# Two transformer blocks on one core: nine operand turns taken from TensorE, waits placed where operands are read, the end by token tile, and a 32-column forget gate

### What is the reference?

```python
def first_block(x, ...):
    a = rms_norm(h, mix_norm)
    q, k, v, f_logit = split(a @ w_in)          # 16 heads of 128, and 16 forget logits
    cum = cumsum(log_sigmoid(f_logit + b_f))
    h = h + causal_softmax(q k^T * scale + cum_q - cum_k) v @ w_out
    up = rms_norm(h, ffn_norm) @ w_up           # 2048 x 11264
    y = conv_b + sum of 3 taps over the tokens of up
    h = h + (silu(y_gate) * y_value) @ w_down   # 5632 x 2048

def second_block(x, ...):
    z = rms_norm_2(h, norm_mix_w) @ w_in
    y_a = hgrn2_scan(...) normed and gated; y_b = chunk_band_attention(...)
    merged = gate_a * (y_a @ w_branch_a) + gate_b * (y_b @ w_branch_b)
    h = h + merged @ w_out
    u = rms_norm_2(h, norm_mlp_w)
    h = h + square(relu(u @ w_up)) @ w_down     # 2048 x 8192 x 2048
    return rms_norm_2(h, norm_final_w)
```

### What was edited?

Nine of the turns (three chunks of the residual after R2, three merged chunks after R5, three of the residual after R6) leave TensorE: VectorE transposes 32 x 32 blocks, POOL sends them through DRAM, ScalarE and VectorE make the two parts from what comes back. The fourth chunk of each stage is still turned on TensorE. TensorE's waits for operands stand at slots 0, 2, 4 and 6, each for the chunk which that slot reads first. The order of OUT1 and the places of the last group's attention steps move by a slot. The forget gate takes hi and lo weights as one operand of 32 columns, in 2 x 16 matmuls, and the halves are added on VectorE. In the last chunk of the first feed-forward the steps of the gate come two slots earlier, and the last downs take other banks. The last two output chunks run all of token tile 0 before token tile 1, and each tile has its own norm, scale and writes of 256 KB.

```diff
-        D1_BANKS, D1_TURN, D1_LAST = [BK[2], BK[3], BK[2], BK[3]], [BK[0], BK[3], BK[0], BK[3]], [BK[0], BK[1], BK[0], BK[3]]
+        D1_BANKS, D1_TURN, D1_LAST = [BK[2], BK[3], BK[2], BK[3]], [BK[0], BK[3], BK[0], BK[3]], [BK[1], BK[0], BK[1], BK[3]]
...
+        BY_BLOCK = [TN_RES1 + m for m in range(3)] + [TN_MERGE + n for n in range(3)] + [TN_RES2 + n for n in range(3)]
...
-        OUT1 = ([(0, k) for k in range(6)] + [(1, k) for k in range(6)] + [(0, 6), (0, 7), (1, 6), (1, 7)]
+        OUT1 = ([(0, k) for k in range(6)] + [(1, k) for k in range(6)] + [(0, 6), (1, 6), (0, 7), (1, 7)]
                 + [(c, k) for c in (2, 3) for k in range(8)])
-        OUT1_END = [14, 16, 24, 32]
+        OUT1_END = [15, 16, 24, 32]
+        RES1_X, RES1_AT = [15, 18, 24], [21, 25]
...
-            at = {"mix": 5, "turn_p": 3, "score": 1, "turn_qk": 0} if last else \
-                 {"mix": 8, "turn_p": 5, "score": 3, "turn_qk": 1}
+            begun = (2, 4, 6, 8) if last else (3, 5, 7, 9)
+            after = {"mix": 4, "turn_p": 2, "score": 0, "turn_qk": -1} if last else \
+                    {"mix": 5, "turn_p": 2, "score": 0, "turn_qk": -2}
...
                     for kt in range(KT):
-                        pe.matmul(o, fw_hi[:, kt, :], A_hi[:, kt, :], start=kt == 0, stop=False)
-                        pe.matmul(o, fw_lo[:, kt, :], A_hi[:, kt, :], start=False, stop=False)
-                        m = pe.matmul(o, fw_hi[:, kt, :], A_lo[:, kt, :], start=False, stop=kt == KT - 1)
+                        pe.matmul(o, fw[:, kt, :], A_hi[:, kt, :], start=kt == 0, stop=False)
+                        m = pe.matmul(o, fw[:, kt, :], A_lo[:, kt, :], start=False, stop=kt == KT - 1)
...
-                for m in range(NCH - 1):
-                    if p == OUT1_END[m] + 2:
-                        pe.wait_ge(res1_out, m + 1)
-                        pe.wait_ge(mixed_lo, FOX_H)
-                        turn(chunk_of_resid(m), TN_RES1 + m)
...
-                if p == 12:
-                    pe.wait_ge(mixed_lo, FOX_H)
+                if p in (12, 14):
+                    pe.wait_ge(mixed_lo, FOX_H - (14 - p))
...
-            downs(R4 - 2, 0, D1_LAST, [(down1_out, 4 * (FFN1 - 1) - 1), None, (down1_out, 4 * (FFN1 - 1) + 1), (down1_out, 4 * (FFN1 - 1))], (gated, FFN1),
+            downs(R4 - 2, 0, D1_LAST, [None, (down1_out, 4 * (FFN1 - 1) - 1), (down1_out, 4 * (FFN1 - 1) + 1), (down1_out, 4 * (FFN1 - 1))], (gated, FFN1),
...
                 if p == 0:
-                    pe.wait_ge(down1_out, 4 * FFN1 - 1)
-                    pe.wait_ge(turn_dve, TN_DOWN1 + 3)
-                if p == 6:
-                    pe.wait_ge(turn_dve, TN_DOWN1 + 4)
+                    pe.wait_ge(down1_out, 4 * FFN1 - 2)
+                if p in (0, 2, 4, 6):
+                    pe.wait_ge(turn_dve, TN_DOWN1 + p // 2 + 1)
...
+            def last_downs():
+                H = NCH
+                pe.wait_ge(up2_lo, FFN2)
+                for q in range(H):
+                    gemm(R_END - 2, q, A_hi, A_lo, q % 2, D2_LAST[q // 2], q % 2 == 0, q % 2 == 1)
+                pe.wait_ge(down2_out, 4 * FFN2 - 3)
+                for t in range(TT):
+                    for q in range(H, 2 * NCH):
+                        if t == 0:
+                            pe.wait_ge(w_lo_ready, RING * (R_END - 2) + q + 1)
...
+                        if q % 2 == 1:
+                            m.then_inc(tile_done, 1)
...
+            def operand_back(n, src, hi, kt, g=None):
+                nth = BY_BLOCK.index(n)
+                act.wait_ge(half_back, 64 * (nth + 1))
+                if g is not None:
+                    for j in range(JT):
+                        v = src.rearrange("p (a j e) -> p j a e", a=4, j=JT)[:, j]
+                        m = act.activation(v, v, ACT.Copy, scale=gain[:, g + kt + j:g + kt + j + 1])
+                    chain.link(m)
+                act.activation(in_tokens(hi[:, kt:kt + JT, :]), from_quads(src), ACT.Copy).then_inc(turn_act, 1)
...
+                    if first and p == 1:
+                        operand_back(TN_RES1 + 2, res1_t[2], A_hi, 2 * JT, G_FFN)
...
-                    if last and p == 2 * SPC - 1:
-                        gate_step(0, i)
+                    if last and p >= 2 * SPC - 2:
+                        gate_step(p - 2 * SPC + 2, i)
...
-                gate_step(q + 1, FFN1 - 1)
+                gate_step(q + 3, FFN1 - 1)
...
+                if n in (1, 2) and s == 7:
+                    operand_back(TN_MERGE + n - 1, block_t, A_hi, (n - 1) * JT)
...
+            def half_blocks(n, x, src, ready):
+                nth = BY_BLOCK.index(n)
+                dve.wait_ge(*ready)
+                if nth:
+                    dve.wait_ge(half_sent, 16 * nth)
+                for t in range(TT):
+                    m = dve.transpose(block_columns(x, t), src(t).rearrange("p (j b q) -> p b j q", j=JT, b=4))
+                m.then_inc(half_block, 1)
...
+                if n and s == 0:
+                    half_blocks(TN_MERGE + n - 1, block_x, lambda t: stage_q[:, t * CW:(t + 1) * CW], (merged_out, n))
...
-                gate_step(q + 1, FFN1 - 1)
-                if q == 4:
+                gate_step(q + 3, FFN1 - 1)
+                if q == 3:
                     dve.wait_ge(turn_act, TN_VALUE + 1)
                     chain.link(conv_taps(FFN1 - 1, 1, 1, turn_ps, u_T))
                     conv_taps(FFN1 - 1, 1, 2, turn_ps, u_T).then_inc(turn_dve, 1)
-                if q == 5:
+                if q == 4:
                     dve.wait_ge(turn_dve, TN_VALUE + 1)
                     dve.tensor_tensor(u_T, u_T, g_T, ALU.mult).then_inc(product, 1)
+                if q == 5:
                     gated_low(FFN1 - 1, B_hi, B_lo)
...
+            split(R_END - 2, NCH)
+            gain_chunk(0)
+            gain_chunk(1)
+            add_tile(0, 2)
+            add_tile(0, 3)
+            gain_tile(0)
+            finish_tile(0)
+            add_tile(1, 2)
+            gain_tile(1)
+            add_tile(1, 3)
+            finish_tile(1)
...
+            def half_trip(n, x, dst, free):
+                nth = BY_BLOCK.index(n)
+                pool.wait_ge(half_block, nth + 1)
+                if nth > 1:
+                    pool.wait_ge(half_back, 64 * (nth - 1))
+                pool.dma_start((half_rows, turn_rows)[nth % 2], x).then_inc(half_sent, 16)
+                pool.wait_ge(half_sent, 16 * (nth + 1))
+                pool.wait_ge(*free)
+                for b in range(4):
+                    pool.dma_start(dst[32 * b:32 * (b + 1), :].rearrange("p (a e) -> p a e", a=4),
+                                   (half_by_quad, rows_by_quad)[nth % 2][b]).then_inc(half_back, 16)
...
-            norm(4)
+            for t in range(TT):
+                pool.wait_ge(sums, 4 + t + 1)
+                pool.tensor_tensor(rstd[:, t:t + 1], ssum[:, t:t + 1], nothalf[:, 0:1], ALU.pow).then_inc(last_rstd, 1)
```

More of the change, by code:

```diff
@@ L159, in build_program @@
         mean_t = small[:, 130:138]
+        final_ssq = small[:, 114:124].rearrange("p (t c) -> p t c", t=TT)
         wait_slot = small[:, 143:144]
@@ L841, in _ @@
                 pe.wait_ge(down2_out, 4 * i - 1)
-            downs2(R_END - 2, 0, FFN2, (A_hi, A_lo), D2_LAST)
+            def last_downs():
[8 more added lines that the diff above has]
+                            pe.wait_ge(w_lo_ready, RING * (R_END - 2) + q + 1)
+                        o, ts = acc[:, D2_LAST[q // 2][t], :], slice(t * P, (t + 1) * P)
+                        for kk in range(SLOT_K):
+                            wh, wl = (w[:, q % RING, kk * CW:(kk + 1) * CW] for w in (w_hi, w_lo))
+                            kt, last = q % 2 * SLOT_K + kk, q % 2 == 1 and kk == SLOT_K - 1
+                            pe.matmul(o, A_hi[:, kt, ts], wh, start=q % 2 == 0 and kk == 0, stop=False)
+                            pe.matmul(o, A_hi[:, kt, ts], wl, start=False, stop=False)
+                            m = pe.matmul(o, A_lo[:, kt, ts], wh, start=False, stop=last)
+                        if q % 2 == 1:
+                            m.then_inc(tile_done, 1)
+            last_downs()
         @block.scalar
@@ L1041, in _ @@
                     if p == OUT1_END[m] + 2:
-                        operand(TN_RES1 + m, A_hi, m * JT, G_FFN)
+                        act.wait_ge(res1_out, m + 1)
                         square(1, m)
+                    if m < 2 and p == RES1_AT[m]:
+                        operand_back(TN_RES1 + m, res1_t[m], A_hi, m * JT, G_FFN)
             def flatten(n, first=False):
@@ L1259, in _ @@
                 if p == 2 + SPC * n and n:
-                    operand(TN_RES2 + n - 1, B_hi, (n - 1) * JT, G_MLP2)
+                    act.wait_ge(res2_out, n)
                     square(3, n - 1)
+                if n in (1, 2) and s == 7:
+                    operand_back(TN_RES2 + n - 1, block_t, B_hi, (n - 1) * JT, G_MLP2)
             def up2_operand(i, hi):
@@ L1271, in ups2 @@
```

(4 more changed lines are left out.)

226 lines of the change are left out of this document (142 added, 84 removed).

### What does the profiler show before the change?

The page is one execution under the profiler, slowest core; times in us unless marked ns, Lnnn a source line. Parts: engine busy times, 40 slices in busy tenths (PEclk is TensorE's granted clock), DMA queues, the critical chain, the costliest instruction groups (busy, mean ns, idle before and its releaser), DMA issues.

```text
span 2570.6 us, 32628 instructions
## 1 busy us (share of the span) xinstructions
PE 2545.2 (99%) x11604; PEld 2114.7 (82%) x11604; DVE 1628.3 (63%) x1812; ACT 1274.0 (50%) x1609; POOL 173.9 (7%) x289
## 2 busy tenths in 40 slices
PE   8999999999999999999999999999999999999998
PEld 7888888888888888878888888888888888888886
DVE  5666655766666666666677555455565666666665
ACT  5555554655555555554343645454444444444444
POOL 0111100100000000000001000000010000000000
PEclk9999999999999999999999999999999999999999
DMA  7877756877777777755556666665677777777775
GB/s 227 257 204 220 204 170 203 241 225 225 226 223 227 223 223 228 207 170 174 157 151 188 209 194 184 181 191 185 187 238 212 222 211 221 213 219 217 215 219 156
DMA packets 264773, 530.04 MB, mean 206 GB/s; under 512 B 20747, under 2 KB 22131, under 8 KB 264563
## 3 DMA queue, kind: packets, MB, share of 16 engines
q1 hardware_dynamic: 243488, 469.82, 60.7%
q0 software_dynamic: 17152, 54.54, 7.7%
q10 hardware_dynamic: 4051, 4.59, 0.5%
HBM read 501.07 MB, written 27.81 MB: 206 GB/s over the span
## 4 chain that ended last, share of the span: by engine, by line
PE 97%; DVE 1%; DMA 1%; ACT 1%; issue 0%; POOL 0%; ACTq 0%; POOLq 0%; SPq 0%
PE acc L449 31%; PE acc L451 31%; PE acc L450 31%; PE acc L704 1%; PE acc L462 1%; PE acc L557 1%; PE acc L564 0%; DMA scratch<-qk_rows 0%; DVE w_lo L1323 0%; PE acc L579 0%; DVE scratch L1533 0%; DMA raw<-in_w 0%; ACT w_hi L855 0%; PE acc L580 0%; PE acc L741 0%
## 5 line engine op out<-in xcount | busy, mean ns | idle before, releaser
L1323 DVE TENSOR_TENSOR w_lo<-raw,w_hi 128x1024 fp32r<-128x1024 f32 x887 | 1080.4, 1222 | 813.8 <-ACT w_hi L855 811.1
L855 ACT ACTIVATE w_hi<-raw 128x1024 fp32r<-128x1024 f32 x887 | 938.6, 1060 | 1060.3 <-PE acc L451 1001.0
L449 PE MATMUL acc<-w_hi,A_hi 128*128 128x512 f32 x1948 | 769.1, 395 | 0.8 <-issue 0.8
L451 PE MATMUL acc<-w_hi,A_lo 128*128 128x512 f32 x1948 | 758.7, 389 | 0.0
L450 PE MATMUL acc<-w_lo,A_hi 128*128 128x512 f32 x1948 | 758.7, 389 | 0.0
L451 PEld LDWEIGHTS acc<-w_hi,A_lo 128*128 128x128 f32 x1948 | 365.7, 188 | 76.9
L449 PEld LDWEIGHTS acc<-w_hi,A_hi 128*128 128x128 f32 x1948 | 365.9, 188 | 75.8 <-issue 1.4
L450 PEld LDWEIGHTS acc<-w_lo,A_hi 128*128 128x128 f32 x1948 | 365.9, 188 | 73.8
L449 PE MATMUL acc<-w_hi,B_hi 128*128 128x512 f32 x800 | 313.9, 392 | 3.1 <-issue 3.1
L451 PE MATMUL acc<-w_hi,B_lo 128*128 128x512 f32 x800 | 312.1, 390 | 0.0
L450 PE MATMUL acc<-w_lo,B_hi 128*128 128x512 f32 x800 | 311.8, 390 | 0.0
(11 more groups left out here) (184 smaller groups left out, 1240.2 us busy)
## 6 DMA issues: line engine op xcount, KB each, us to landing
raw<-in_up SPq DMA_DIRECT2D x304, 512.0 KB, 4.2
raw<-in_w SPq DMA_DIRECT2D x271, 512.0 KB, 4.1
raw<-in_down SPq DMA_DIRECT2D x216, 512.0 KB, 4.6
raw<-in_wo SPq DMA_DIRECT2D x64, 512.0 KB, 3.9
up_rows<-scratch POOLq DMA_DIRECT2D x21, 512.0 KB, 5.1
scratch<-up_rows POOLq DMA_DIRECT2D x84, 128.0 KB, 5.1
raw<-in_wa SPq DMA_DIRECT2D x16, 512.0 KB, 4.9
raw<-in_wb SPq DMA_DIRECT2D x16, 512.0 KB, 4.7
```

The costliest lines, as they stand in the source:

```text
L449: pe.matmul(o, hi[:, kt, ts], wh, start=first and kk == 0, stop=False)
L451: m = pe.matmul(o, lo[:, kt, ts], wh, start=False, stop=last and kk == SLOT_K - 1)
L855: act.activation(w_hi[:, q % RING, :], raw[:, q % RING, :], ACT.Copy).then_inc(w_hi_ready, 1)
L1323: dve.tensor_tensor(w_lo[:, q % RING, :], raw[:, q % RING, :], f32(w_hi[:, q % RING, :]), ALU.subtract).then_inc(w_lo_ready, 1)
```

### How fast was the old version?

| | us |
|---|---|
| median of 3 runs | 2572.66 (2571.8 to 2572.88) |
| the profiled execution | 2572.82 |
| its span, first to last instruction | 2570.6 |
| TensorE busy | 2545.2 (99%) |
| VectorE busy | 1628.3 (63%) |
| ScalarE busy | 1274.0 (50%) |
| GpSimd busy | 173.9 (7%) |

### What was expected?

TensorE, busy 99% of the span, was taken as the bound; savings of 8.2 + 1.9 + 1.85 + 4.1 + 0.95 + 5.3 = 22.3 us from 2572.8 gave 2550.5 us, range 2547.0 to 2556.5.

### What happened to the run time?

The kernel now needs 0.69% less time.

The changed kernel takes 2555.23 us in the median (2554.41 to 2556.28), beside 2572.77 for the kernel before: a ratio of 0.9931, with an interval of 0.9914 to 0.9949. That is faster by 0.7%, inside the range and 4.7 us above the forecast. A later group of runs gave 2554.34 (ratio 0.9924, 0.9908 to 0.9941). The profiled execution took 2554.41 with a span of 2552.6, so 1.8 us lie around the span.

What follows compares the result with a forecast made beforehand.

Steps and rivals of the forecast that it cites:

- The nine turns: R2, R5 and R6: nine turns taken off TensorE, 0.91 us each, save 8.2 us.
- The forget gate: Forget gate's matmuls: 16 of 48 go at 0.117 us each, saving 1.9 us.
- The second slot of R2: TensorE's late start at R2's second slot goes because scores are asked for one slot later: 1.85 us saved.
- R3's last downs: Stop of 3.3 us ahead of R3's last downs shrinks to 0.6 and the lower clock goes: 4.1 us saved.
- Start of R4: TensorE's wait for the third operand at R4's start goes, as slot 0 needs only the first: 0.95 us saved.
- The end: After TensorE's last matmul, finishing by token tile cuts 12.8 us to 7.5: 5.3 us saved.
- the first rival: R3's last downs: the gate chain gains nothing, the stop stays near 3 us, the clock falls; 2554.6 us, chance 6%.
- the turns' time is not given back: Rival on the nine turns: trips make splits late by what a turn cost; 2558.7 us, chance 7%.
- the change does not reach the path: Rival for the whole kernel: ScalarE and VectorE are the true pace; about 2572 us, chance 2%.
- slow trips: Rival on the nine trips through DRAM: at 27 us a trip they stop TensorE; 2600 us, chance 3%.

### Why was the prediction right, and where it was not?

**The nine turns** (-8.2): right. 21.76 us for eight slots without a turn, 0.92 us a turn in the run that puts three back. The block transposes with strided views took 1.30 us, as taken, and the reads that GpSimd issues 0.55 us. The one thing missing was VectorE's wait for the write, with a margin of 8.7 us.

**The forget gate** (-1.9): -1.98. The 32 matmuls are 0.114 us apart, the 48 of before 0.117.

**The second slot of R2** (-1.85): -1.72 in the two profiles. It is not the same in each execution: in the run with the 135 DMAs, the same up to there, a stop of 0.98 us remained.

**R3's last downs** (-4.1): -5.0, with no stop where 0.6 us was to remain, and 1.7 us for the clock where the prediction had 1.4. The stretch of the earlier trace rows began ahead of the low clock and ended before it did; in the kernel before, the lower level (1.2 GHz) lasted from 1104.64 to 1108.06:

```profile
1104.64:1108.06 3.42, 3.42 (x10) 2.67 (x9) 3.42 (x4) 0.00 (x0) 0.11 (x1) 0.50 0.43 134
```

The other step that was off is the trip of the last up chunk: I kept ScalarE's wait for it as before. On the clock of the kernel before (6.0 us later there) ScalarE had the data at 1075.7, not 1077.18, VectorE's taps began at 1079.7 and not 1081.3, and gated_low ended 1.55 us sooner than counted. The share of the banks, 1.1, was right (1.2 alone), but it does not add to the rest. Two slots earlier, at 1090.66 and 1090.64, the same code stopped in two later runs (roots off GpSimd, 135 DMAs) for 0.83 and 0.55 us, waiting for an add of VectorE; the profile of the changed kernel has no stop there.

**Start of R4** (-0.95): -0.96, right.

**The end** (-5.3): -0.4, the step that failed, and outside its bounds of -4.0 and -6.2. Of the 4.9 us that are missing, 3.5 are GpSimd's. What failed is the last piece, "0.9 us to the end as before". That piece was not SyncE's alone: GpSimd's drain, 8.36 us from its last root, ended in the same fifth of a microsecond. The prediction moved the writes forward and left the drain out. The drain starts with the last root, 1.8 us sooner relative to the last matmul than before (2.4 instead of 4.2), and got 1.4 us longer: that is the 0.4 us. With the root elsewhere the end comes to 8.9 us, and the term would have been -3.9.

The other 1.4 us, 8.9 instead of 7.5, lie ahead of that piece. The prediction's figures, counted from the end E of the last matmul, are those at which a step is done. It had the gain of tile 1's chunk 2 done at E + 0.1; it was done at E + 0.75, because VectorE stood 0.79 us until ScalarE had squared that chunk (the row of DVE above), a wait that the prediction had not counted. Each step behind it is late by as much: the last add E + 1.35 (0.75 predicted), the root done at E + 2.99 (2.35), the first issue at E + 3.8 (3.0). And the prediction let only the last 256 KB take time, which makes E + 6.6 for the data (7.5 less the 0.9); they stopped at E + 8.0, for the four pieces together moved for 3.3 us.

The sum: 17.6 us up to the last matmul (17.0 predicted) and 0.4 behind it (5.3 predicted) make 18.0 of the spans, 17.5 of the medians. The terms up to the last matmul come to 17.9 as measured; in this profile 0.5 us went again at 85.67, where TensorE waited for ScalarE. That the time lies in the range although one term failed is luck in part: the others came out near or beyond their good bounds, and the range was wide. By the time alone, 2555.2, the first rival (2554.6) would look nearer than the forecast (2550.5); only the traces tell them apart.

**The rivals.** That the gate chain gains nothing, that the turns' time is not given back, and that the change does not reach the path are refuted by the stretches above. Of slow trips the delayed runs show what they would have cost: from just ahead of the stop to the last matmul they lose 7.0 and 10.8 us, for one trip whose data came some 8 and 12 us after ScalarE wanted them. The trips were as quick as in R3: GpSimd's issues took 0.55 to 0.58 us each, also beside VectorE's subtracts and adds. The 3100 ns that the Trainium skill gives in "SBUF — State Buffer", section "A bandwidth-pool intuition that's wrong (but worth ruling out)", are for a DMA beside a copy on VectorE, and these operations did not meet them. The rule of the Trainium skill to transpose on TensorE ("VectorE: DVE Perf Modes", "Rules for kernel authors") would have cost 0.92 us a turn in this kernel.

### What carries over to other kernels?

Before you shorten an end, list everything that has to finish there, the engines' closing instructions too; two that end within 0.2 us of each other look like one, and the end moves no further than the later of them. Give GpSimd its last instruction early. In a chain that crosses engines, ask of each step which engine it waits for. Of a block that is written out and filled again, count the wait of the engine that fills it, not only of the one that reads the result.

### What did the runs show of the hardware?

GpSimd's closing drain lasted 7.6 to 9.2 us from the end of its last operation where that was a root or a memset, the same within 0.01 us in five programs with the nine trips (9.15) and in four without them (7.6); behind a DMA issue it lasted 11.7 and 11.8 us. VectorE's and ScalarE's in the changed kernel took 1.2 and 1.3 us, SyncE's 0.01.

The clock after a stop of TensorE is not told by the length of the stop alone. Ahead of R3's last downs a stop of 3.3 us was followed by a granted clock of 0.58 in the kernel before, and in the kernel with the new end alone, the same up to there, a stop of 3.3 us was followed by 1.00:

```profile
1101.48 0.39 PE L455 MATMUL acc<-w_hi,C_lo 128*128 128x512 f32 x1
1104.99 0.47 PE L453 MATMUL acc<-w_hi,B_hi 128*128 128x512 f32 x1 [3.12 <-issue]
...
1105.00:1108.40 3.40, 3.40 (x15) 2.84 (x16) 3.40 (x4) 0.68 (x2) 0.62 (x1) 1.00 0.31 86
```

At the second slot of R2 the same code stopped for 1.85 us in the profile of before, with the full clock behind it, and for 2.2 and 2.7 us in the runs with the banks and the gate steps, with the lower clock behind it; in the latter, from the end of the stop on:

```profile
309.20:312.60 3.40, 3.31 (x12) 2.75 (x13) 1.79 (x6) 1.54 (x5) 0.00 (x0) 0.72 0.46 167
```

In the run with the new end a stop of 2.7 us there had the full clock behind it. So the prediction's loss for the clock held for one execution, not for each, and the expectation for the first delayed trip, that a stop of over 3 us is followed by the lower clock, is not a rule. The stops of 4.5 and 7.7 us of the delayed trips were both followed by 1.2 GHz (0.52 and 0.50 above).
